# Attention with its head loops written out, one head's modulation columns a phase earlier, and all transposes of a step between two halves of the next projection

## The chip, the cores and the metric

The kernel runs on one core of a Trainium2 chip. The metric is the device time of one execution in microseconds (us), here the median of three executions: 3374.97 us before (3372.28 to 3377.22).

## What is computed

The reference is one inference step of a diffusion backbone: two layers over 128 context tokens and 1024 latent tokens of width 1024. Layer 0 mixes tokens by differential attention, layer 1 by pooling, and each layer ends in a mixture of 16 experts. The change lies in layer 0's attention:

```python
def diff_attention(q, k, v, lam):            # 8 heads, two halves of 64 each
    ...
    def block(qi):                           # 128 queries
        s = jnp.einsum('bqhcd,bkhcd->bhcqk', qi, k).astype(jnp.float32)
        p = jax.nn.softmax(s, axis=-1)
        a = p[:, :, 0] - lam * p[:, :, 1]
        return jnp.einsum('bhqk,bkhe->bqhe', a.astype(v.dtype), v)
```

Context queries see 128 context keys; latent queries see 1024 latent and 128 cached keys (KEYS = 1152), with rotary positions. Before it stands the modulation: SiLU of the condition times `w_mod`, whose last four of six parts the attention stage computes on the side.

## The kernel before

`attention` has one block of code per engine: PE (TensorE), ACT (ScalarE), DVE (VectorE) and SP, which issues the loads and stores. Each is a list written in the order in which it runs, and semaphores tie the lists together. There are eight heads (H = 8) and nine query tiles of 128 rows (TT = 9; tile 8, called LAST, holds the context).

A **prologue** projects head 0. Then come seven **phases** h = 0 to 6: phase h attends with head h while PE projects head h + 1. Phases 0 to 5 run in a `Fori` loop of three passes with two phases each, so their semaphore targets are computed in registers; phase 6 (`more=False`) is written out after the loop. Head 7 is a written-out **tail** without projection.

A phase has nine **steps**, one per query tile n. PE's pieces in a step are:

- `scores(h, n, s)`, L771: six matmuls for each half s into banks 0 to 2 and 3 to 5 (two for tile 8).
- `turn_a_next(h, n-1, i)`, L783: nine 128x128 transposes of the last tile's probabilities, in three groups i of 4, 4 and 1, all into bank 6. Groups 1 and 2 wait (PT_ok) until ACT has evacuated the group before.
- `part(h+1, n, i)`, L730: the next head's projection into bank 7, 24 matmuls in four parts of six. Part 0 waits for v_done, ACT's evacuation (`values`) of the tile before.
- `turn_next(h, n)`, L747 and L751: two transposes of rotated q and k into bank 0.
- `times_v_next(h, n-1)`, L799: 18 matmuls of probabilities and values.

DVE's pieces are `rotate` (L1047 to L1058; L1041 and L1042 for tile 8), `row_max` of each half (L1091), `modulate` (L1084: one chunk of a head's share of the modulation), `difference` (L1098 to L1102: the two exponentials made into one), and `low` (L1070 and L1073: the low parts of q and k, which frees bank 0). ACT's are `values` (L905), `exp` of each half (L928; L932 for tile 8), `aT_out` (L938, the evacuations of the transposes), `high` (L917 and L919) and `o_out_of` (L945). `scores(h, n, 0)` waits for lo_ok, the end of the last tile's `low`.

Each new head's weights are split into a high part by ACT (`split_high`, L955) and a low part by DVE (`split_low`, L1108), four pieces each. After a phase's last tile, `sums` on PE (L825) reduces the modulation and `mod_columns` on DVE (L1121) writes the columns out. The second half's scores of the next phase wait for that (modc_done), since both use bank 4.

In the tail ACT and DVE also split the output weights (`wo_high` L962, `wo_low` L1114). Three of their eight rows are loaded ahead, the other five by SP as the splits free their places. SP works its list in order: `load_mod` (L643, waits for `modulate`), stores (L710), then these loads (L669).

The loop around the phases, as each engine has it (here PE, L871):

```python
with pe.Fori(0, LEFT // 2) as i:
    phase(i * 2, 0, True)
    phase(i * 2 + 1, 1, True)
phase(H - 2, 0, False)
```

## Time and profile before

| | before |
|---|---|
| median of three runs | 3374.97 us |
| the profiled execution's own time | 3376.99 us |
| its span, first to last instruction | 3375.2 us |
| PE busy | 3185.0 us (94%) |
| DVE busy | 1311.7 us (39%) |
| ACT busy | 816.9 us (24%) |
| prologue's first projection | 72.7 us |
| phase 0's first scores | 122.9 us |
| tail's first scores | 750.5 us |
| last matmul of attention | 818.9 us |

The page gives shares over the whole span, most of which is the experts' matmuls; attention is its first quarter. There the timeline shows what each engine does and what ended its idle time (in square brackets), the windows show the busy time and the granted PE clock of a stretch (1.00 is 2.4 GHz, 0.50 is 1.2 GHz), and the waits sum up who waited for whom. PE is the matmul engine, PEld its weight loads.

### The profile page before, as it was taken

How to read it: one execution, taken by the hardware profiler on the slowest of the kernel's cores; microseconds unless marked ns; L12 is line 12 of the kernel's file. 1: busy time of each engine (PE TensorE's matmuls, PEld its weight loads, DVE VectorE, ACT ScalarE, POOL GpSimd, SP SyncE). 2: the span in 40 equal slices, each digit the busy share in tenths (PEclk: the TensorE clock that was granted, in tenths of full speed). 3: DMA queues.
4: the chain of work that ended last, by engine and by line, in shares of the span. 5: the costliest groups of instructions: out<-in, count | busy, mean ns of one | idle time of the engine just before them, and what ended most of it. 6: DMA issues, size and time to landing. Idle time of an engine off the chain costs nothing. (4 is left out here: it accounts for less than half of the span.)

```text
span 3375.2 us, 59325 instructions
## 1 busy us (share of the span) xinstructions
PE 3185.0 (94%) x23722; PEld 3060.0 (91%) x23722; DVE 1311.7 (39%) x2889; ACT 816.9 (24%) x1961; POOL 286.2 (8%) x396
## 2 busy tenths in 40 slices
PE   6999999997989999999999998979999999999994
PEld 3898989986879999999999998879999999999994
DVE  5787878888563232223222323672100110001002
ACT  3455555555321111111111111521111111111111
POOL 2000000000100000100010001300010001000102
PEclk8999999998979999999999999879999999999997
DMA  6111111113458897888789877678778877887773
GB/s 224 37 52 53 54 52 55 51 34 102 169 198 309 304 309 259 307 305 307 258 306 311 303 259 170 195 253 281 246 265 294 288 248 262 295 288 250 261 260 125
DMA packets 427071, 725.80 MB, mean 215 GB/s; under 512 B 22277, under 2 KB 346278, under 8 KB 426822
## 3 DMA queue, kind: packets, MB, share of 16 engines
q1 hardware_dynamic: 411364, 685.14, 59.0%
q0 software_dynamic: 15200, 38.94, 5.0%
q8 instruction: 71, 1.16, 0.1%
q14 instruction: 50, 0.41, 0.0%
q10 hardware_dynamic: 386, 0.15, 0.0%
HBM read 675.91 MB, written 48.26 MB: 215 GB/s over the span
## 5 line engine op out<-in xcount | busy, mean ns | idle before, releaser
L1987 PE MATMUL bank<-ex_xT,ring 128*128 128x144 f32 x11264 | 1393.3, 287 | 16.3 <-DVE ex_xT L2071 8.5
L1987 PEld LDWEIGHTS bank<-ex_xT,ring 128*128 128x128 f32 x11264 | 1386.6, 191 | 24.1 <-issue 14.8
L2009 PE MATMUL bank<-ex_hid,ring 128*128 128x144 f32 x5632 | 699.9, 287 | 0.0
L2009 PEld LDWEIGHTS bank<-ex_hid,ring 128*128 128x128 f32 x5632 | 692.9, 190 | 0.1
L2124 DVE TENSOR_TENSOR ex_hid<-ex_ge,bank 128x432 f32<-128x432 f32 (+1 forms) x128 | 72.5, 567 | 1178.6 <-PE bank L1987 1178.6
L2037 ACT ACTIVATE ex_ge<-bank 128x432 f32<-128x432 f32 (+1 forms) x128 | 64.0, 500 | 1156.9 <-PE bank L1987 1156.9
L2045 ACT ACTIVATE ex_yT<-bank,modc 128x128 f32<-128x128 f32 x256 | 95.2, 372 | 751.3 <-PE bank L2009 751.3
L730 PE MATMUL bank<-whh,hTh 128*128 128x384 f32 x576 | 215.4, 374 | 16.7 <-DVE whl L1108 13.6
L2141 DVE TENSOR_SCALAR ex_yeC<-bank,valC 128x128 f32<-128x128 f32 x32 | 11.2, 351 | 507.2 <-PE bank L2025 507.2
L730 PE MATMUL bank<-whh,hTl 128*128 128x384 f32 x576 | 195.5, 339 | 0.0
L730 PE MATMUL bank<-whl,hTh 128*128 128x384 f32 x576 | 194.9, 338 | 0.0
L771 PE MATMUL bank<-qk 128*128 128x384 f32 (+1 forms) x800 | 163.9, 351 | 22.5 <-ACT P L928 13.6
L1933 POOL DMA_INDIRECT xres_lat<-ex_ye,ex_si x32 | 52.2, 1631 | 1557.7 <-ACT ex_ye L2051 1557.7
L1091 DVE TENSOR_REDUCE nm<-bank 128x1 f32<-128x1152 f32 x144 | 172.9, 1234 | 14.2 <-PE bank L771 14.1
L771 PEld LDWEIGHTS bank<-qk 128*128 128x128 f32 x800 | 139.7, 194 | 38.3 <-ACT P L928 16.3
L928 ACT ACTIVATE P<-bank,nm 128x1152 f32<-128x1152 f32 x126 | 154.1, 1223 | 42.2 <-DVE nm L1091 40.8
L799 PE MATMUL bank<-V,PT 128*128 128x128 f32 x1168 | 150.7, 281 | 4.7 <-ACT PT L938 4.6
L799 PEld LDWEIGHTS bank<-V,PT 128*128 128x128 f32 x1168 | 138.6, 193 | 15.3 <-ACT PT L938 8.4
L730 PEld LDWEIGHTS bank<-whh,hTh 128*128 128x128 f32 x576 | 110.5, 192 | 20.4 <-DVE whl L1108 8.3
L2085 DVE SCALAR_TENSOR_TENSOR ex_macc<-ex_wm,silu,ex_macc 128x384 f32<-128x384 f32 x210 | 120.2, 614 | 2.1
L938 ACT ACTIVATE PT<-bank 128x512 f32<-128x512 f32 (+1 forms) x200 | 97.1, 485 | 83.1 <-PE bank L783 83.0
L730 PEld LDWEIGHTS bank<-whl,hTh 128*128 128x128 f32 x576 | 110.5, 192 | 0.0
(302 smaller groups left out, 3010.2 us busy)
## 6 DMA issues: line engine op xcount, KB each, us to landing
ring<-in_expert_w_gate SPq DMA_DIRECT2D x96, 1536.0 KB, 8.8
ring<-in_expert_w_up SPq DMA_DIRECT2D x96, 1536.0 KB, 12.5
ring<-in_expert_w_down SPq DMA_DIRECT2D x96, 1536.0 KB, 12.2
ring<-in_expert_w_gate SPq DMA_DIRECT2D x32, 1024.0 KB, 6.3
ring<-in_expert_w_up SPq DMA_DIRECT2D x32, 1024.0 KB, 8.8
ring<-in_expert_w_down SPq DMA_DIRECT2D x32, 1024.0 KB, 18.7
ex_wm<-in_w_mod SPq DMA_DIRECT2D x16, 1536.0 KB, 10.5
wmA<-in_w_mod SPq DMA_DIRECT2D x64, 256.0 KB
```

What stands on the lines that cost most here:

```text
L730: last = nc.tensor.matmul(bank[:, b, 0:3 * VD], x[:, c, t * P:(t + 1) * P], y[:, c], start=(n == 0), stop=(n == 3 * DC - 1))
L771: last = nc.tensor.matmul(bank[:, 3 * s + b, 0:width], q[:, s, m, n * P:(n + 1) * P], k[:, par, s, k0:k0 + width], start=(m == 0), stop=(m ...
L799: last = nc.tensor.matmul(bank[:, b, 0:VD], PT[:, i * P:(i + 1) * P], V[:, par, j], start=(i == 0), stop=(i == len(tiles) - 1))
L928: nc.scalar.activation(dst[:, 0:KEYS].rearrange("p (b n) -> p b n", b=3), bank[:, 3 * s:3 * s + 3, 0:384], ACT.Exp, bias=nm[:, s:s + 1], a ...
L938: nc.scalar.activation(PT[:, lo:hi], bank[:, 6, 0:hi - lo], ACT.Copy).then_inc(S["PT_ok"], 1)
L1091: nc.vector.tensor_reduce(nm[:, s:s + 1], src, AX.XY if n < LAST else AX.X, ALU.max, negate=True).then_inc(S["mx_done"], 1)
L1987: last = nc.tensor.matmul(bank[:, banks[j % 2], f * CAP:(f + 1) * CAP], wv[:, c, f * P:(f + 1) * P], xT[:, c], start=(c == 0), stop=(c == ...
L2009: last = nc.tensor.matmul(bank[:, YB[m // 3], (m % 3) * CAP:(m % 3 + 1) * CAP], wv[:, q, m * P:(m + 1) * P], hid[:, f], start=(f == 0), st ...
L2037: nc.scalar.activation(ge[:, j % 2, 0:nf * CAP], bank[:, GB[j % 2], 0:nf * CAP], ACT.Silu).then_inc(S["silu_ok"], 1)
L2045: nc.scalar.activation(yT[:, m, 0:P], src[:, 0:P], ACT.Copy, scale=gate[:, 0:1])
L2085: last = (nc.vector.scalar_tensor_tensor(dst, wm[:, c], k, dst, ALU.mult, ALU.add) if c else nc.vector.tensor_scalar(dst, wm[:, c], k, Non ...
L2124: nc.vector.tensor_tensor(hid[:, PIECE0[j]:PIECE0[j] + nf].rearrange("p f s -> p (f s)"), ge[:, j % 2, 0:n], bank[:, UB[j % 2], 0:n], ALU. ...
```

## The change

The change has five parts.

1. The `Fori` loops go: the six phases are written out on all four engines, with constant semaphore targets.
2. In a step PE runs two parts of the projection, then all three groups of transposes in a row, into banks 6, 2 and 1, then `turn_next`, the other two parts, and `times_v_next` last. Group 1 now waits for the first `exp` of the step (which frees banks 0 to 2) instead of an evacuation. ACT runs both `exp` first and the three evacuations after them; in step 8 the second `exp` stays behind the evacuations.
3. The modulation runs a head earlier: `modulate`, `load_mod`, `sums` and `mod_columns` of head 0 move into the prologue, head h + 1's into phase h, and the tail has none.
4. At a phase's end DVE's first `split_low` goes ahead of the last `difference`, and ACT's evacuation for tile 8 ahead of the split of the weights.
5. In the prologue the last tile's projection is cut in two around the transposes of the tile before, and head 1's first part moves behind phase 0's first scores.

```diff
+                A_BANKS = (6, 2, 1)
...
@@ sync
-                        load_mod(h, True)
+                        load_mod(h + 1, more)
...
+                    load_mod(0, True)
                     store_kv(0, 0)
...
-                    load_mod(H - 1, False)
@@ tensor
-                    def turn_a(h, n, i, p0):
+                    def turn_a(h, n, i, p0, b=6):
                         if i == 0:
                             pe.wait_ge(S["a_done"], TT * h + n + 2)
-                        else:
+                        elif b == 6:
                             pe.wait_ge(S["PT_ok"], NT_A * h + 3 * n + i)
...
                         if i == 0:
                             pe.wait_ge(S["o_evac"], TT * h + n + 1)
-                        turn_a(h, n, i, P0[:, n % 2])
+                        elif i == 1:
+                            pe.wait_ge(S["exp_done"], 2 * TT * h + 2 * n + 5)
+                        turn_a(h, n, i, P0[:, n % 2], A_BANKS[i])
...
-                        for i in range(1, 4):
+                        for i in range(1 if h else 0, 4):
                             part(h + 1, 0, i)
                         for n in range(1, TT):
                             scores(h, n, 0, par, True)
                             scores(h, n, 1, par, True)
-                            turn_a_next(h, n - 1, 0)
                             part(h + 1, n, 0)
-                            turn_a_next(h, n - 1, 1)
                             part(h + 1, n, 1)
+                            for i in range(3):
+                                turn_a_next(h, n - 1, i)
                             turn_next(h, n)
-                            turn_a_next(h, n - 1, 2)
                             part(h + 1, n, 2)
+                            part(h + 1, n, 3)
                             if n < LAST:
                                 times_v_next(h, n - 1, par)
-                            part(h + 1, n, 3)
...
-                        sums(h)
+                        sums(h + 1)
...
-                        qkv(0, t, 6 + t % 2)
+                        cut = 3 * DC if t < LAST else 3 * DC // 2
+                        qkv(0, t, 6 + t % 2, 0, cut)
...
                         turn(0, t, t % 2)
+                        if t == LAST:
+                            qkv(0, t, 6 + t % 2, cut)
...
-                    part(1, 0, 0)
-
-                    with pe.Fori(0, LEFT // 2) as i:
-                        phase(i * 2, 0, True)
-                        phase(i * 2 + 1, 1, True)
+                    sums(0)
+
+                    for h in range(LEFT):
+                        phase(h, h % 2, True)
...
-                        if n == TT:
-                            sums(h)
@@ scalar
                             if n:
                                 values(h + 1, n - 1, 7, 1 - par)
-                                aT_out(h, n - 1, 0)
                             exp(h, n, 0, P0[:, n % 2])
+                            if n < LAST:
+                                exp(h, n, 1, P0[:, n % 2])
                             if n:
-                                aT_out(h, n - 1, 1)
-                            exp(h, n, 1, P0[:, n % 2])
-                            if n == LAST and more:
-                                split_high(h + 2, 0)
+                                for i in range(3):
+                                    aT_out(h, n - 1, i, A_BANKS[i])
+                            if n == LAST:
+                                exp(h, n, 1, P0[:, n % 2])
+                                if more:
+                                    split_high(h + 2, 0)
                             if n:
-                                aT_out(h, n - 1, 2)
                                 high(h + 1, n, 0, 1 - par)
...
                         o_out_of(h, LAST - 1, 6)
+                        aT_out(h, LAST, 0)
                         if more:
                             high(h + 2, 0, KC_BANK, par)
-                            split_high(h + 2, 1)
-                        aT_out(h, LAST, 0)
...
@@ vector
                             row_max(h, n, 1)
                             if n < DC:
-                                modulate(h, n)
+                                modulate(h + 1, n)
+                            elif more:
+                                split_low(h + 2, 0)
                             difference(h, n, P0[:, n % 2])
...
-                        if more:
-                            split_low(h + 2, 0)
...
-                        mod_columns(h)
+                        mod_columns(h + 1)
...
                         rotate(0, t, 6 + t % 2)
+                        if t < DC:
+                            modulate(0, t)
                         low(0, t, t % 2, 0)
...
+                    mod_columns(0)
...
-                        if n < DC:
-                            modulate(h, n)
```

How the change moves instructions shows best at three places. First ACT in a step in the middle of a phase (P is the pair of exponentials, numbered 685 and 686; PT holds the evacuated transposes; qk is what `high` writes). Before:

```order
L938 ACTIVATE PT<-bank 128x512
L923 REGISTER_ALU
L928 ACTIVATE P_685,ssum<-bank,nm 128x1152
L936 REGISTER_ALU
L938 ACTIVATE PT<-bank 128x512
L923 REGISTER_ALU
L926 REGISTER_ALU
L928 ACTIVATE P_686,ssum<-bank,nm 128x1152
L936 REGISTER_ALU
L938 ACTIVATE PT<-bank 128x128
L910 REGISTER_ALU
L917 ACTIVATE qk<-bank 64x2x128
```

and with the change:

```order
L905 ACTIVATE V<-bank 128x128
L928 ACTIVATE P_685,ssum<-bank,nm 128x1152
L928 ACTIVATE P_686,ssum<-bank,nm 128x1152
L938 ACTIVATE PT<-bank 128x512 x2
L938 ACTIVATE PT<-bank 128x128
L917 ACTIVATE qk<-bank 64x2x128
```

The two exponentials now follow each other, all three evacuations come after them, and the register operations are gone.

Second DVE at a phase's end, from the last tile's maxima to its rotation (whl are the low weights of the head after next). Before:

```order
L1091 TENSOR_REDUCE nm<-bank 128x1 x2
L1096 REGISTER_ALU
L1098 RECIPROCAL rec<-ssum 128x2
L1099 SCALAR_TENSOR_TENSOR cneg<-rec,ssum,nlam 128x1
L1102 SCALAR_TENSOR_TENSOR P_685<-P_686,cneg,P_685 128x128
L1107 ISA
L1108 TENSOR_TENSOR whl<-wraw,whh 128x768
L1036 REGISTER_ALU
L1041 TENSOR_SCALAR rot<-bank 128x128
```

and with the change (lines from here on are one lower):

```order
L1107 TENSOR_TENSOR whl<-wraw,whh 128x768
L1097 RECIPROCAL rec<-ssum 128x2
L1098 SCALAR_TENSOR_TENSOR cneg<-rec,ssum,nlam 128x1
L1101 SCALAR_TENSOR_TENSOR P_685<-P_686,cneg,P_685 128x128
L1040 TENSOR_SCALAR rot<-bank 128x128
```

The split of the weights, which waits for ACT's high part, stands ahead of the difference and the rotation instead of between them.

Third SP in the tail (wmA is the modulation's weight, wraw the place for the output weights). Before:

```order
L665 DMA heads_lat<-ot 128x8x128
L665 DMA heads_ctx<-ot 128x128
L643 DMA wmA<-in_w_mod 128x512 x6
L710 DMA heads_lat<-ot 128x2x128
L669 DMA wraw<-in_attn_wo 128x1024 x5
```

and with the change:

```order
L666 DMA heads_lat<-ot 128x8x128
L666 DMA heads_ctx<-ot 128x128
L710 DMA heads_lat<-ot 128x2x128
L670 DMA wraw<-in_attn_wo 128x1024 x5
```

The six loads of the modulation's weight, each of which waits for DVE, no longer stand ahead of the output weights.

## Rows read from the trace of the kernel before

**Rows 1.** Windows: stretch, length, busy (count) of PE PEld DVE ACT POOL, PEclk, DMA.

```profile
199.19:229.14 29.95, 28.07 (x181) 25.52 (x180) 23.49 (x48) 17.45 (x43) 0.00 (x0) 1.00 0.35 100
287.80:321.04 33.24, 29.14 (x182) 27.23 (x181) 23.58 (x48) 17.56 (x43) 0.00 (x0) 0.95 0.32 91
468.38:503.03 34.65, 29.90 (x181) 27.73 (x180) 23.58 (x48) 17.45 (x43) 0.00 (x0) 0.90 0.32 88
321.04:350.41 29.37, 29.37 (x196) 27.93 (x195) 25.10 (x45) 16.38 (x39) 0.00 (x0) 1.00 0.09 28
771.88:785.42 13.54, 11.18 (x81) 10.18 (x80) 13.40 (x17) 9.44 (x18) 0.00 (x0) 1.00 0.13 41
785.42:801.27 15.85, 7.47 (x43) 7.11 (x41) 8.84 (x11) 5.64 (x10) 0.00 (x0) 0.68 0.37 125
801.27:807.11 5.84, 5.60 (x42) 5.11 (x41) 4.84 (x7) 5.00 (x10) 0.00 (x0) 1.00 0.32 90
```

**Rows 2.** Waits, phases 0 to 6: who waited <- for whom: us, times, longest.

```profile
PEld bank L771 <- DVE qk L1073: 9.4, 42, 0.2
...
PE bank L771 <- issue: 7.2, 3, 3.7
...
PEld bank L783 <- ACT PT L938: 2.0, 7, 0.3
```

**Rows 3.** Timeline of DVE in one step of phase 2 (start, length, instruction, idle before).

```profile
341.99 2.62 DVE L1091 TENSOR_REDUCE nm<-bank 128x1 f32<-128x1152 f32 x2
344.53 1.41 DVE L1084 SCALAR_TENSOR_TENSOR acc<-wmA,silu,acc 128x512 f32<-128x512 f32 x2
346.99 0.17 DVE L1098 RECIPROCAL rec<-ssum 128x2 f32<-128x2 f32 x1 [1.06 <-ACT P L928]
...
348.90 0.42 DVE L1070 TENSOR_TENSOR qk<-bank,qk 64x256 fp32r<-64x256 f32 x1
```

**Rows 4.** Timeline of ACT in the same step.

```profile
345.64 1.23 ACT L928 ACTIVATE P<-bank,nm 128x1152 f32<-128x1152 f32 x1
...
346.99 0.38 ACT L917 ACTIVATE qk<-bank 64x256 fp32r<-64x256 f32 x1
...
348.05 0.27 ACT L919 ACTIVATE qk<-bank 64x128 fp32r<-64x128 f32 x1
```

**Rows 5.** Timeline of PE at the loop's second return, phases 3 to 4.

```profile
484.94 4.20 PE L771 MATMUL bank<-qk 128*128 128x384 f32 x12 [3.67 <-issue]
492.29 2.24 PE L771 MATMUL bank<-qk 128*128 128x384 f32 x12
```

**Rows 6.** Timelines of PE, ACT and DVE in step 8 of phase 0.

```profile
202.30 0.60 ACT L938 ACTIVATE PT<-bank 128x512 f32<-128x512 f32 x1 [1.00 <-PE bank L783]
...
203.14 0.84 ACT L955 ACTIVATE whh<-wraw 128x768 fp32r<-128x768 f32 x1
...
204.02 0.96 DVE L1108 TENSOR_TENSOR whl<-wraw,whh 128x768 fp32r<-128x768 f32 x1
205.77 0.29 DVE L1041 TENSOR_SCALAR rot<-bank 128x128 f32<-128x128 f32 x1 [0.79 <-PE bank L730]
...
206.46 0.27 PE L747 MATMUL bank<-ident,rot 128*128 128x128 f32 x1
```

**Rows 7.** Timelines of SP's queue and of ACT in the tail.

```profile
755.28 31.72 SPq L643 DMA_DIRECT2D wmA<-in_w_mod  x6
...
787.53 22.30 SPq L669 DMA_DIRECT2D wraw<-in_attn_wo  x5
...
792.97 1.06 ACT L962 ACTIVATE woh<-wraw 128x1024 fp32r<-128x1024 f32 x1 [8.11 <-DMA wraw<-in_attn_wo]
```

**Rows 8.** Timelines of PE and DVE at the end of the prologue.

```profile
120.81 0.66 PE L730 MATMUL bank<-whh,hTh 128*128 128x384 f32 x1 [5.61 <-DVE whl L1108]
...
124.73 1.36 DVE L1091 TENSOR_REDUCE nm<-bank 128x1 f32<-128x1152 f32 x1 [2.33 <-PE bank L771]
```

**Rows 9.** DMA queues in phase 6, 663.1 to 750.5: packets, MB, share.

```profile
q8 instruction: 5, 0.08, 0.4%
```

More of the change, by code:

```diff
@@ L696, in _ @@
                     load_kc(1)
+                    load_mod(0, True)
                     store_kv(0, 0)
-                    with sp.Fori(0, LEFT // 2) as i:
-                        phase(i * 2, 0, True)
-                        phase(i * 2 + 1, 1, True)
+                    for h in range(LEFT):
+                        phase(h, h % 2, True)
                     sp.wait_ge(S["w_lo"], 4 * H)
@@ L782, in turn_a @@
                         for j in range(*tiles):
-                            last = nc.tensor.transpose(bank[:, 6, (j - tiles[0]) * P:(j - tiles[0] + 1) * P],
+                            last = nc.tensor.transpose(bank[:, b, (j - tiles[0]) * P:(j - tiles[0] + 1) * P],
                                                        p0[:, j * P:(j + 1) * P], ident[:])
@@ L868, in _ @@
                     turn(1, 0, KC_BANK)
-                    part(1, 0, 0)
-                    with pe.Fori(0, LEFT // 2) as i:
-                        phase(i * 2, 0, True)
-                        phase(i * 2 + 1, 1, True)
+                    sums(0)
+                    for h in range(LEFT):
+                        phase(h, h % 2, True)
                     phase(H - 2, 0, False)
@@ L933, in exp, with aT_out @@
                                                  accum_out=ssum[:, n % 2, s:s + 1]).then_inc(S["exp_done"], 1)
-                    def aT_out(h, n, i):
+                    def aT_out(h, n, i, b=6):
                         act.wait_ge(S["aT_mm"], NT_A * h + 3 * n + i + 1)
                         lo, hi = ((0, 512), (512, 1024), (1024, KEYS))[i] if n < LAST else (0, N_CTX)
-                        nc.scalar.activation(PT[:, lo:hi], bank[:, 6, 0:hi - lo], ACT.Copy).then_inc(S["PT_ok"], 1)
+                        nc.scalar.activation(PT[:, lo:hi], bank[:, b, 0:hi - lo], ACT.Copy).then_inc(S["PT_ok"], 1)
                     def o_out_of(h, m, b):
@@ L983, in phase @@
                         o_out_of(h, LAST - 1, 6)
+                        aT_out(h, LAST, 0)
                         if more:
                             high(h + 2, 0, KC_BANK, par)
-                            split_high(h + 2, 1)
-                        aT_out(h, LAST, 0)
-                        if more:
-                            split_high(h + 2, 2)
-                            split_high(h + 2, 3)
+                            for i in range(1, 4):
+                                split_high(h + 2, i)
                         o_out_of(h, LAST, 6)
@@ L1004, in _ @@
                         split_high(1, i)
-                    with act.Fori(0, LEFT // 2) as i:
-                        phase(i * 2, 0, True)
-                        phase(i * 2 + 1, 1, True)
+                    for h in range(LEFT):
+                        phase(h, h % 2, True)
                     phase(H - 2, 0, False)
@@ L1117, in mod_columns @@
                     def mod_columns(h):
-                        dve.wait_ge(S["modcol_mm"], h + 2)
+                        dve.wait_ge(S["modcol_mm"], h + 1)
                         first, n = 2 * DC + MA // P * h, MA // P
@@ L1138, in phase @@
                                 low(h + 1, n, 0, 1 - par)
-                        if more:
-                            split_low(h + 2, 0)
                         rotate(h + 1, LAST, 7)
@@ L1161, in _ @@
                         split_low(1, i)
-                    with dve.Fori(0, LEFT // 2) as i:
-                        phase(i * 2, 0, True)
-                        phase(i * 2 + 1, 1, True)
+                    mod_columns(0)
+                    for h in range(LEFT):
+                        phase(h, h % 2, True)
                     phase(H - 2, 0, False)
```

3 lines of the change are left out of this document (removed).

## The prediction

> **What bounds the kernel now.** I read the page first for where attention lies, then windows by stretch, then the waits and the timelines inside a step. The chip ends when PE ends, and in attention PE is nearly always busy: in the three steps from 321.04 us to 350.41 us PE is busy for 29.37 of 29.37 us, 9.79 us a step [rows 1]. Such a row hides one thing. A weight load counts as PE's work only while it runs, and the waits show that the first weight load of the scores waits about 0.22 us for DVE's `low`, 42 times, 9.4 us in all [rows 2]. So a step is tied to a chain through ACT and DVE that is as long as PE's own work.
>
> Outside the steps there are four places with real idle time. Every return of the loop: "issue" ends PE's wait there, 7.2 us in three waits, the longest 3.7 us [rows 2]. The end of the prologue: 5.61 us until a weight is split [rows 8]. Every phase's end, where DVE's list is the longest. And the tail, where one step took 15.85 us and its neighbour 5.84 us [rows 1].
>
> **The loops written out.** From the last step of a phase to step 2 of the next took 29.95 us where the loop ran on. At its two returns it took 33.24 and 34.65 us [rows 1]. The excess is 3.29 + 4.70 = 8.0 us. Part of it is the wait itself. Part is PE's clock: after the second return's 3.67 us the twelve scores took 4.20 us, and 2.24 us one step later [rows 5], and the mean granted clock of the two stretches is 0.95 and 0.90 instead of 1.00 [rows 1]. With no branch the whole excess goes: **-8.0 us**. If a cause other than the branch is behind it, nothing goes; the first is nearer, as the wait comes only where the loop returns.
>
> **The step.** No work is removed, so the gain is the wait at its start. In the step in rows 3 and 4, the first maxima end at 341.99 + 2.62/2 = 343.3. Today ACT evacuates a group of transposes before each exponential, and the second exponential starts at 345.64 and ends at 346.87 [rows 4]. With both in a row the second starts at about 343.3 + 1.2 = 344.55 and ends at 345.8. DVE is through with `modulate` at 344.53 + 1.41 = 345.94 [rows 3], so `difference` starts at about 346.0 instead of 346.99, and the 1.06 us for which it waits today are gone [rows 3]. The three evacuations now follow, and `high` starts where it does today, near 346.9, since the same ACT work lies before it; it ends at 348.05 + 0.27 = 348.32 [rows 4]. `low` then starts at about 348.35 instead of 348.90 [rows 3]: 0.55 us earlier, while PE's wait is only 0.22. So PE becomes the bound of the step, and the wait vanishes: up to -9.4 us. I take 0.19 us a step, as some of the first weight load is never hidden: 42 x 0.19 = **-8.0 us**, with bounds of 0 (the chain finds another link) and -9.4.
>
> Bringing the transposes together gains nothing by itself. The rows show that a transposing load waited for an evacuation only 2.0 us in seven phases [rows 2]. The Trainium skill, Perfetto Trace Analysis, section Matmuls, says that independent groups should rotate through banks, so that the evacuation of one runs beside the next group. By that rule three banks instead of one are worth at most those 2.0 us, and the sum would be 3348. Seven waits in seven phases are one to a phase; I place them in step 1, whose end DVE's chain sets anyway (below), so I count zero.
>
> **The phase's end.** Here the change costs. In step 8, counted from its first scores at 199.19, where the first stretch begins [rows 1], the transposes now come only after the scores (0.7 us), a wait for v_done (estimated at 0.2) and twelve projections (2.1, as rows 5 show 2.24 for twelve of their size with the last one's tail): near 3.0. The first group is through at 3.6. One evacuation with the exponential behind it takes ACT 203.14 - 202.30 = 0.84 us today [rows 6]; two more evacuations, a full and a quarter one, are estimated at 0.7 from that row's 0.60. So ACT splits the high weights from about 5.1; today that starts at 203.14, so 3.95 [rows 6]. DVE's low split starts 0.88 us after ACT's (203.14 and 204.02), so now at 6.0, takes 0.96, and the difference now stands behind it (0.7 us): the rotation of the last tile starts at 7.65 instead of 205.77 - 199.19 = 6.58 [rows 6]. PE's transposes of that rotation come 0.69 us after it (205.77 and 206.46): 8.35 instead of 7.27. Today DVE waits there 0.79 us for PE [rows 6]; now PE has done four value tiles by 7.3 and waits 1.05 us. Behind it stand the other value tiles, `sums`, head h + 2's keys and the weight splits, all as long as before. Moving ACT's last evacuation forward gives back 0.6 us of a later PE wait, but the next phase's first maxima hang on DVE's list, not on PE. I take +1.05 us at each of six boundaries (phase 6 has no split): **+6.3 us**. Bounds: 0, if this hides behind the last tile, and 4.70 each, the dearer return, if the clock falls too.
>
> Steps 0 and 1 keep their length. In step 1 PE now waits for v_done before both parts instead of after the first transposes, but DVE's chain from the first maxima to `low` sets that step's end in both orders.
>
> **The prologue.** `modulate` adds two instructions of 1.41 us in all [rows 3] per tile between `rotate` and `low`, where DVE waits for ACT's `high`; a tile's 24 matmuls take PE about 4.4 us at the rate of rows 5 and DVE's own work there is about 2.8, so I count it as hidden; uncovered, eight would cost 11.3 us. Today PE waits 5.61 us for the first weight split, multiplies at low clock, and only then does its scores; DVE waits 2.33 us for them after the splits [rows 8]. Now the scores come before that part, and DVE's maxima can start when its splits and the 0.2 us of columns are done, near 122.7 instead of 124.73: **-2.0 us**, bounds -2.3 and, uncovered, +11.3.
>
> **The tail.** SP's list holds six loads of the modulation's weight that wait for DVE, from 755.28 over 31.72 us, and the output weights only after them, at 787.53 [rows 7]. ACT stands 8.11 us for the first [rows 7], PE with it, and the clock falls: 15.85 us with a mean clock of 0.68 [rows 1]. Without `modulate` in the tail this load leaves when its place is free, about 773, and lands 792.97 - 787.53 = 5.4 us later, 5 us before ACT wants it. The step falls to 5.84 us: -10.0. The two steps before it take 13.54 us [rows 1], as DVE is their bound with maxima, difference, output split and 1.41 us of `modulate`; without that they take 5.84 each: -1.9. At the end DVE is up to 1.41 us earlier and `sums` is gone; I take -1.1. **-13.0 us**, bounds -1.9 and -14.
>
> **The sum** is -8.0 - 8.0 + 6.3 - 2.0 - 13.0 = -24.7 us against the profiled execution's 3376.99: 3352.3. That execution lies 2.0 us above the median of the three runs, so I predict **3350 us**. A difference below 0.2%, 6.7 us, can't be told from none.
>
> **Rivals.** *The steps stay bound by the chain* (12%): `high` still follows the same ACT work, and if it and not `difference` holds `low`, the 8.0 us stay: 3358. Against it: `low` follows `difference` at once in rows 3. *The phase's end costs nothing* (9%): 3344. For it speaks that the last tile's PE work is small, against it the walk above. *The clock falls at the phases' ends* (7%): PE idles there at three places within a few us, and a fall costs about 4.20 - 2.24 = 2.0 us [rows 5]; six make +12: 3362. *The output weights still come late* (3%): they would cost about 10 again: 3360. *Slower, written-out code stalls PE* (3%): the code of a phase comes in five blocks [rows 9], 35 in seven phases; if each made PE wait as at a loop's return, 3.2 us, they would add 112 us: 3462. It decides from 0.9 us a block, 31.4 us in all. Against it: phase 6 and the tail are written out already, fetch their blocks, and no wait on "issue" outside the three returns stands in rows 2. *Slower, the bunched transposes lower the clock* (2%): a fall in each of 42 steps costs 2.0 us, 84 in all: 3434. In the rows the clock is 1.00 through steps with eleven transposes in four places [rows 1]. The Trainium skill, TensorE: Matmul & The Clock Gate, Part 4, says that transposes don't count as PE activity in the same way; by that rule the bunches are where the clock would fall. No run here shows eleven in a row.
>
> **The numbers.** My forecast has 64%. Its own range from the bounds is 3345 to 3355. The range that holds eight in ten takes in the rivals from 3344 to 3362 and some of the bounds around them: 3341 to 3364. Faster by more than 0.2% is everything below 3368: all but the two slower rivals (5%) and 3% for several mishaps together. So faster 0.92, the same 0.03, slower 0.05.
>
> **What would show it.** In the changed trace: no wait on "issue" of 3 us between phases; a middle step of about 9.6 us, without waits of the scores for `low`; a wait of PE for DVE's last rotation of about 1 us in six phases; output weights asked for some 22 us after the tail's first scores and no wait of ACT for them, and tail steps of 5.84 us. The forecast is wrong if the step stays at 9.78, if a phase's end grows by more than 2 us, or if the matmuls after it run at 1.2 GHz.

## The result, and the profile after

The changed kernel takes **3338.73 us** (median of four executions, 3336.80 to 3340.28), the kernel before in the same session 3374.08 us (3372.28 to 3377.22): a ratio of 0.9894, 95% interval 0.9877 to 0.9911, 35.4 us less. The forecast was 3350 us with a range of 3341 to 3364. The sign was right and the time lies just below the range. The gain is 35 us where 25 were forecast, so most of this section asks where the other 10 come from.

The profiled execution took 3336.80 us, its span is 3334.8. The windows of the changed kernel, with the columns of [rows 1]: three phase ends (from a phase's last step to step 2 of the next; the second and third are those where the loop returned), three middle steps of phase 2, and of the tail the two steps before step 6, then step 6.

```profile
198.00:228.85 30.85, 27.34 (x183) 25.99 (x182) 23.09 (x49) 17.58 (x44) 0.00 (x0) 1.00 0.34 96
285.77:316.65 30.88, 27.37 (x183) 26.00 (x182) 23.09 (x49) 17.58 (x44) 0.00 (x0) 1.00 0.34 97
461.37:492.25 30.88, 27.37 (x183) 26.00 (x182) 23.09 (x49) 17.58 (x44) 0.00 (x0) 1.00 0.34 96
326.10:354.58 28.48, 28.48 (x198) 28.37 (x197) 25.27 (x46) 16.29 (x39) 0.00 (x0) 1.00 0.10 29
757.44:769.10 11.66, 11.19 (x81) 10.20 (x80) 10.65 (x13) 9.98 (x19) 0.00 (x0) 1.00 0.34 101
769.10:774.94 5.84, 5.61 (x43) 5.11 (x41) 5.47 (x7) 5.00 (x10) 0.00 (x0) 1.00 0.31 94
```

Against [rows 1], every phase end now takes the same 30.88 us: less than at the two returns (33.24 and 34.65) and 0.93 more than at the others (29.95). A middle step takes 28.48 / 3 = 9.49 us instead of 9.79. The tail's step 6 fell from 15.85 to 5.84, the two before it from 13.54 to 11.66.

The waits of PE in phases 0 to 6 of the changed kernel (us, times, longest):

```profile
PEld bank L730 <- ACT V L905: 11.5, 13, 1.5
...
PE bank L771 <- issue: 8.5, 7, 1.2
PEld bank L747 <- DVE rot L1041: 5.9, 6, 1.0
...
PEld bank L783 <- ACT P L928: 1.2, 6, 0.2
```

Of [rows 2], the 42 waits of the scores for `low` are gone, and so are the 3 us at the returns. The wait on issue that remains is another one: seven times at most 1.2 us, once a phase, at the second half's scores, which wait for `mod_columns`. New are six waits of about 1 us for the last rotation, as forecast. The waits of the projection for ACT's values have grown, which was not forecast: in the kernel before they were 6.3 us in 13 waits, the longest 0.6; now one in each step 1 is near 1.5. The transposes' waits for an exponential (last line) are small.

One middle step, DVE first, then ACT's three evacuations, then PE from the transposes on:

```profile
339.48 1.41 DVE L1083 SCALAR_TENSOR_TENSOR acc<-wmA,silu,acc 128x512 f32<-128x512 f32 x2
340.94 0.17 DVE L1097 RECIPROCAL rec<-ssum 128x2 f32<-128x2 f32 x1
...
344.45 0.29 DVE L1072 TENSOR_TENSOR qk<-bank,qk 64x128 fp32r<-64x128 f32 x1
```

```profile
340.81 1.24 ACT L938 ACTIVATE PT<-bank 128x512 f32<-128x512 f32 x3
```

```profile
339.87 1.15 PE L783 MATMUL bank<-ident,P 128*128 128x128 f32 x9
340.86 0.27 PE L747 MATMUL bank<-ident,rot 128*128 128x128 f32 x1
340.96 0.27 PE L751 MATMUL bank<-ident,rot 128*128 128x128 f32 x1
340.99 0.42 PE L730 MATMUL bank<-whh,hTh 128*128 128x384 f32 x1
341.25 0.34 PE L730 MATMUL bank<-whl,hTh 128*128 128x384 f32 x1
341.43 0.34 PE L730 MATMUL bank<-whh,hTl 128*128 128x384 f32 x1
...
343.16 2.17 PE L801 MATMUL bank<-V,PT 128*128 128x128 f32 x18
345.09 0.77 PE L771 MATMUL bank<-qk 128*128 128x384 f32 x3
```

`difference` follows `modulate` at once (the 1.06 us of [rows 3] are gone), `low` ends at 344.45 + 0.29 = 344.74, and the scores start at 345.09: 0.35 us of room, so PE is the bound. The step fell by 0.30 us, though, and the wait for `low` explains only part of it. The rest shows in the same step of the kernel before:

```profile
346.83 0.29 ACT L938 ACTIVATE PT<-bank 128x128 f32<-128x128 f32 x1
347.18 2.08 PEld L799 LDWEIGHTS bank<-V,PT 128*128 128x128 f32 x18
347.19 2.27 PE L799 MATMUL bank<-V,PT 128*128 128x128 f32 x18
```

There `times_v` waits too. ACT's third evacuation ends at 346.83 + 0.29 = 347.12, and the first weight load of the values starts at 347.18, 0.15 us after the one before it has ended. The 18 matmuls then take 2.27 us; in the changed kernel the evacuations end at 340.81 + 1.24 = 342.05, `times_v` starts 1.1 us later, and the same 18 take 2.17. Neither the busy time nor the list of waits shows this loss: a matmul is recorded 0.34 us long while the next one starts 0.17 us after it, so PE looks busy throughout. In the list of waits that weight load has only 15 entries (8.4 us, the longest 1.0), nearly all at phase ends; most of the waits in the middle steps are too short for it.

It can be measured from one start to the next. Usual are 0.173 us from a 384-wide matmul to the next, 0.109 from a transpose and 0.112 from a value matmul: 9.45 us a step. What the 42 middle steps lose beyond that, in us a step:

| place | before | changed |
|---|---|---|
| the scores' start (the wait for `low`) | 0.18 | 0.00 |
| the first value matmuls (the wait for the third evacuation) | 0.10 | -0.01 |
| everything else | 0.06 | 0.04 |
| the step | 9.79 | 9.49 |

Changes from one kind of work to another cost next to nothing. The first projection after the transposes takes 341.25 - 340.99 = 0.26 us to the start of the next instead of 0.17, but the transpose ahead of it took only 340.99 - 340.96 = 0.03 instead of 0.11: together 0.29 instead of 0.28.

In the tail SP asks for the output weights 22.5 us after the first scores (736.00), and ACT meets no wait for them:

```profile
758.53 23.62 SPq L670 DMA_DIRECT2D wraw<-in_attn_wo  x5
```

At the prologue's end PE's idle time is smaller but its clock is lower (windows of 15 us, the changed kernel, then the kernel before):

```profile
117.00:132.00 15.00, 11.44 (x50) 10.90 (x50) 12.51 (x23) 7.81 (x16) 0.00 (x0) 0.66 0.30 87
```

```profile
117.00:132.00 15.00, 10.61 (x52) 10.22 (x52) 11.77 (x21) 6.51 (x12) 0.00 (x0) 0.77 0.20 56
```

DVE's first maxima start 1.65 us earlier, counted from the first projection (123.88 - 73.51 against 124.73 - 72.71). But the first tile's whole projection now stands behind the scores, and DVE's rotation waits for it:

```profile
131.86 0.42 DVE L1046 TENSOR_TENSOR m<-bank,ctab 128x256 f32<-128x256 f32 x1 [0.88 <-PE bank L730]
```

**The ledger** of the two profiled executions, worked out from the starts of scores and projections in both traces, in us:

| place | forecast | measured |
|---|---|---|
| six phase ends (loops and split together) | -8.0 + 6.3 = -1.7 | 187.7 to 185.2: -2.5 |
| 42 middle steps | -8.0 | 411.1 to 398.5: -12.6 |
| first projection to step 2 of phase 0 | -2.0 | 67.8 to 67.5: -0.3 |
| tail | -13.0 | 68.4 to 55.2: -13.2 |
| before the first projection, and phase 6's last step | 0 | +0.9 |
| after attention's last matmul | 0 | 2556.3 to 2543.6: -12.7 |
| sum | -24.7 | -40.4 |

This execution of the kernel before was one of its slower ones (2.9 us above the session's median), the changed kernel's was 1.9 below its own; that is nearly all of the difference between 40.4 and 35.4. A third of the gain lies in stages whose code the change does not touch.

The untouched stages differ mainly at two places. The first is about 23 us after attention, in 57 matmuls; the second is the pooling stage, from its first matmul to the second layer's experts. Windows of the kernel before, then of the changed kernel:

```profile
841.57:853.90 12.33, 12.33 (x57) 10.57 (x57) 3.74 (x4) 2.30 (x3) 2.59 (x4) 0.72 0.34 129
853.90:2108.84 1254.94, 1217.79 (x9498) 1190.53 (x9497) 408.98 (x1002) 172.63 (x442) 113.50 (x156) 0.98 0.81 273
2108.84:2245.80 136.96, 106.65 (x642) 97.22 (x642) 93.70 (x236) 60.38 (x111) 32.91 (x45) 0.79 0.71 223
```

```profile
813.77:822.97 9.20, 9.20 (x57) 8.05 (x57) 3.74 (x4) 2.30 (x3) 2.59 (x4) 1.00 0.49 173
822.97:2077.05 1254.08, 1216.98 (x9498) 1189.68 (x9497) 409.05 (x1002) 172.64 (x442) 113.70 (x156) 0.98 0.81 273
2077.05:2206.47 129.42, 103.18 (x641) 94.06 (x642) 93.59 (x236) 60.49 (x111) 33.36 (x45) 0.82 0.74 234
```

The 57 matmuls take 12.33 us at a mean clock of 0.72 and 9.20 at 1.00: 3.1 us that are clock alone. The first layer's experts between take 0.9 less and the second layer's, at the end, 1.1. The pooling stage takes 7.5 us less. What starts it are loads of `pr_xt`, which SP issues at 2108.80 in the kernel before; ACT's first work on them (before, then changed, where SP issues at 2077.01):

```profile
2115.30 1.06 ACT L2380 ACTIVATE pr_sq<-pr_xt 128x1024 f32<-128x1024 f32 x1 [21.02 <-DMA pr_xt<-xres_lat]
```

```profile
2080.39 1.06 ACT L2377 ACTIVATE pr_sq<-pr_xt 128x1024 f32<-128x1024 f32 x1 [17.92 <-DMA pr_xt<-xres_lat]
```

That is 6.50 us from the issue against 3.38. In the kernel before, the DMA queues of just this stretch hold one packet of code, in the changed kernel none (2108.80 to 2115.30):

```profile
q1 hardware_dynamic: 376, 1.38, 82.9%
q8 instruction: 1, 0.02, 1.0%
```

The code is not left out in the changed kernel, it comes later: the next packet of that queue starts 15.49 us after the issue, and in the 200 us from the issue on both kernels fetch ten.

### The profile page after: what moved, and what is told of

It reads as the page before. It is cut to its first block and busy times, and to the rows that moved or that the text cites. A ratio compares the mean times of both kernels' runs of the same rounds, so it can differ in the third digit from the quotient of the medians.

```text
span 3334.8 us, 57904 instructions
## 1 busy us (share of the span) xinstructions
PE 3156.5 (95%) x23722; PEld 3058.4 (92%) x23722; DVE 1313.2 (39%) x2889; ACT 816.2 (24%) x1961; POOL 286.4 (9%) x396
## 5 line engine op out<-in xcount | busy, mean ns | idle before, releaser
L730 PE MATMUL bank<-whh,hTh 128*128 128x384 f32 x576 | 202.0, 351 | 16.6 <-ACT V L905 8.6
L730 PEld LDWEIGHTS bank<-whh,hTl 128*128 128x128 f32 x576 | 109.2, 190 | 0.0
```

The lines of the kernel that those rows point to most:

```text
L730: last = nc.tensor.matmul(bank[:, b, 0:3 * VD], x[:, c, t * P:(t + 1) * P], y[:, c], start=(n == 0), stop=(n == 3 * DC - 1))
```

## The experiments

Each is told against the changed kernel's second run (below) or the kernel before, by stretches of its own profile. Middle steps and phase ends repeat to a few hundredths of a us where the clock is the same; prologue and tail vary by up to about 1 us. The median of the kernel before was 3374.3 to 3375.2 in these sessions, 3371.0 in the last.

**Both kernels once more.** No edit.

> The kernel before once more, for a second profile. Theory of chance (where the half-clock stretches fall in the later stages differs from one execution to the next): from attention's last matmul to the end not 2556.3 us again but off by several us, with attention itself at 818.9 within 0.5. Theory of a cause in the change: 2556 again within 1.5 us.

> The changed kernel once more, for a second profile and a timing in the same job. Theory of chance: from attention's last matmul to the end several us off the 2543.6 of its first profile. Theory of a cause in the change: 2544 again within 1.5 us. Attention's last matmul near 791 in both, its middle steps 9.49, its phase ends 30.88.

The kernel before took 3373.49 us, the changed one 3337.81 (ratio 0.9891, 0.9876 to 0.9906). From attention's last matmul to the end: 2552.3 and 2543.6 us. The changed kernel repeats to 0.1 us, so its shorter later stages are no chance of one execution. The kernel before is 4.0 below its first profile there, 3.7 of it in the pooling stage (133.28 instead of 136.95), and its attention was 3.9 longer, not within 0.5: its returns took 34.24 and 34.49, a third end 30.92, its tail 1.2 more. So of the first pair's 12.7 us, 8.7 to 12.7 belong to the change, and the rest to the kernel before, whose pooling stage varies from one execution to the next; its 57 matmuls took 12.3 us both times.

**The loops written out, alone** (PE's list; the other three engines' alike).

```diff
-                    with pe.Fori(0, LEFT // 2) as i:
-                        phase(i * 2, 0, True)
-                        phase(i * 2 + 1, 1, True)
+                    for h in range(LEFT):
+                        phase(h, h % 2, True)
```

> The kernel before with its six phases written out and nothing else. The step of the theory on trial (the branch back is the whole cost): the two stretches from the last step of a phase to step 2 of the next that took 33.24 and 34.65 us fall to 29.95 like the others, the waits on issue of 3 us go, attention ends 8.0 us earlier, about 3366 us. Rival (written-out code costs time in fetching): the middle steps go from 9.78 to the 9.84 that phase 6 showed, 30 steps or more by 0.06, so 2 us of the 8 are given back, about 3368. From attention's last matmul to the end of the span I expect 2556 us as before, if later stages depend on their own code alone.

Measured 3363.44 us, 11.8 less than before (0.9966, 0.9952 to 0.9979). Windows of its end at the first return, and of three middle steps:

```profile
289.74:319.60 29.86, 28.04 (x181) 25.54 (x181) 23.47 (x48) 17.54 (x43) 0.00 (x0) 1.00 0.35 100
329.46:359.02 29.56, 29.56 (x195) 27.90 (x196) 25.24 (x45) 16.41 (x39) 0.00 (x0) 1.00 0.11 28
```

Both returns fell to 29.86, 8.2 us in all, and the middle step grew to 9.86, 36 x 0.08 = 2.9 us back: the numbers of theory and rival both hold. That the 2.9 us are fetching, as the rival has it, is not shown. They lie at the scores' start, where the weight load's wait is 0.29 us instead of 0.22 and ends on issue, not on `low`. Attention's last matmul comes at 816.9 instead of 818.9, since the tail took 1.4 and the prologue 1 us more. The part nobody expected: from attention's last matmul to the end it took 2548.1 us. Its pooling stage took 129.69 like the changed kernel's, ACT starts 3.47 us after the first load, and no packet of code lies there. The 57 matmuls took 12.31, as before.

**The modulation a head earlier, alone** (`modulate`, `load_mod`, `sums`, `mod_columns` as in the change; loops and steps as before).

> The kernel before with its modulation a head earlier and nothing else (loops kept, steps in the old order). Predicted terms: the tail, from head 7's first scores to the last matmul, falls from 68.4 to about 55.4 us; the phases stay at 88.5 to 92.5; the prologue does not grow by more than 1 us. Attention ends about 13 us earlier. On the later stages: if the changed kernel's 12.7 us there (2556.3 us before, 2543.6 changed, from attention's last matmul to the end) come from how the tail ends, this run shows them too (2544, time 3349); if they are chance of the single profiled execution or come from elsewhere, it lies near 2550 to 2556, time 3357 to 3361.

Measured 3358.94 us (0.9954, 0.9941 to 0.9968). The tail took 54.87 us, 13.5 less, and from the first projection to step 2 67.9 against 67.8, so the prologue hides its 11.3 us of `modulate`. The later stages took 2549.0, with the packet of code in the pooling stage's first loads (4.71 us to ACT's start). How the tail ends is not the cause of the packet.

**A loop again, in the changed kernel** (phases 1 to 4; PE's list, the other three engines' alike).

```diff
-                    for h in range(LEFT):
-                        phase(h, h % 2, True)
+                    phase(0, 0, True)
+                    with pe.Fori(0, 2) as i:
+                        phase(i * 2 + 1, 1, True)
+                        phase(i * 2 + 2, 0, True)
+                    phase(5, 1, True)
```

> The changed kernel with phases 1 to 4 in a loop of two passes again. Attention: the one return inside (phase 2 to 3) costs 3.3 to 4.8 us, the middle steps of the loop may be a few hundredths shorter or longer. Later stages, theory that a fetch of code follows the loop: a 16 KB instruction packet falls again into the first 2.5 us of the pooling stage's first loads, its first ACT instruction starts 4.7 to 6.5 us after the first load is issued instead of 3.3 to 3.6, and from attention's last matmul to the end takes 2548 to 2552 us instead of 2544 to 2546; time about 3346. Rival (where the fetch falls depends on the length of the code, not on the loop): 3.3 to 3.6 and 2544 to 2546 stay, time about 3342.

Measured 3342.83 us (0.9908, 0.9893 to 0.9923), about 5 more than the changed kernel. The one return made its phase end 33.33 us, 2.4 more, less than expected. The packet is back, and with it the late start (SP issues at 2081.05; the queues are those of 2081.05 to 2086.43):

```profile
q1 hardware_dynamic: 331, 1.20, 81.2%
q8 instruction: 1, 0.02, 1.1%
```

```profile
2086.43 1.06 ACT L2389 ACTIVATE pr_sq<-pr_xt 128x1024 f32<-128x1024 f32 x1 [19.88 <-DMA pr_xt<-xres_lat]
```

Pooling took 132.97 us, the later stages 2549.0. Over all kernels run: with a loop (the kernel before twice, the modulation alone, this one) the packet is there, ACT starts 4.71 to 6.50 us after the issue, and the stage takes 131.4 to 137.0; in the ten written out it is not, 3.28 to 3.78, and 129.4 to 129.9. So packet, late start and loop go together in all 14 profiles. That the loop is the cause is not shown, for the length of the code changes with it: three phases of code in the kernel before, five here, seven written out. In the written-out kernels the packet starts 14.3 to 15.6 us after the issue instead of 1.7 to 2.5, so the place in the code where a fetch falls remains a rival, and this run, which changes both, can't decide.

**PE's pieces back in their old places,** exponentials in a row, three banks.

```diff
-                            part(h + 1, n, 0)
-                            part(h + 1, n, 1)
-                            for i in range(3):
-                                turn_a_next(h, n - 1, i)
+                            turn_a_next(h, n - 1, 0)
+                            part(h + 1, n, 0)
+                            turn_a_next(h, n - 1, 1)
+                            part(h + 1, n, 1)
...
```

> The changed kernel with PE's pieces of a step back in their old places (a group of transposes before the first, the second and the third part of the projection, times_v between the third and the fourth), the exponentials still in a row and the three groups still in three banks. Prediction's own step (the gain was the wait at the step's start, and joining the pieces is worth nothing): a middle step stays at 9.49 us. Theory now (PE loses time at each change from one kind of work to the next, and the joined order has six instead of ten): the step goes to 9.6 to 9.75 us with no wait of the scores for low, 42 steps, 5 to 11 us slower than the changed kernel.

Measured 3370.93 us, 33 more than the changed kernel; a middle step 10.14 us. Both numbers expected missed, since a wait came that neither had: the second group, in bank 2, now stands before the exponential that frees it.

```profile
PE bank L783 <- ACT P L929: 26.0, 49, 1.4
```

The 49 waits are 42 of 0.40 us, one in each middle step, and seven of 1.3 to 1.45 in the steps 1. The wait costs more than this idle time: from start to start the second group of transposes comes 0.62 us late in a middle step. Without that the step is 10.14 - 0.62 = 9.52, so the old order of PE's own work is only 0.03 longer than the joined one: the prediction's own step is nearly right here, and the theory of a price for each change of work is not.

**The exponentials apart,** the joined order kept.

```diff
+                            if n:
+                                aT_out(h, n - 1, 0, A_BANKS[0])
                             if n < LAST:
                                 exp(h, n, 1, P0[:, n % 2])
                             if n:
-                                for i in range(3):
+                                for i in range(1, 3):
                                     aT_out(h, n - 1, i, A_BANKS[i])
```

> The changed kernel with ACT's first evacuation of transposes between the two exponentials again, PE's joined order kept. If the chain through ACT and DVE has room enough, the step stays at 9.49. By the rows of the changed kernel it has about 0.3 us: the first group of transposes ends 5.2 us after the step's start, the second exponential would go from 4.0 to 5.8 and low's end with it by 1.5 us or so, so the step is 10.4 to 11 us and the kernel 40 to 60 us slower than the changed one; the joined transposes then need the exponentials in a row.

Measured 3374.43 us; a middle step 10.24, a little under what was expected. The scores wait for `low` again, 0.5 us of idle time each (0.76 from start to start, the whole growth of the step):

```profile
PE bank L771 <- DVE qk L1074: 24.5, 49, 0.5
```

So either half of the reorder alone makes a step of 10.14 or 10.24, longer than the 9.78 before; together they make 9.49.

**One run of the projection more** (part 3 behind `times_v` again).

```diff
-                            part(h + 1, n, 3)
                             if n < LAST:
                                 times_v_next(h, n - 1, par)
+                            part(h + 1, n, 3)
```

> The changed kernel with the projection's last part behind times_v again (six matmuls moved, one run of the projection more in a step, nothing else). Theory: the first matmul of a run of the projection that follows transposes or times_v takes 0.26 us from its start to the next one's, the others 0.17, so each run more costs about 0.09 us: middle step 9.57 instead of 9.49, 42 steps, 3.5 us. If only the waits mattered, it stays at 9.49.

Measured 3354.87 us, 17 more; a middle step 9.72. The theory (9.57) missed, and so did the step that stays at 9.49, since a wait came back: with six matmuls less ahead of it, `times_v` waits for an evacuation in each of the 42 middle steps.

```profile
PEld bank L801 <- ACT PT L938: 12.3, 42, 0.3
```

From start to start that wait costs 0.24 us a step, which is all of the growth, 9.72 - 9.49 = 0.23; the extra run costs nothing that can be seen. Most of the other 7 us lies in the phase ends, 31.8 instead of 30.9.

**The low split behind the difference again.**

```diff
-                            elif more:
-                                split_low(h + 2, 0)
                             difference(h, n, P0[:, n % 2])
+                            if n == LAST and more:
+                                split_low(h + 2, 0)
```

> The changed kernel with the first low split of the weights behind the last difference again, nothing else. Prediction's step (the split ahead of the difference delays the last rotation and DVE's list, 1.05 us a phase end): from the last step of a phase to step 2 of the next 30.88 goes to 29.9 to 30.3 at six ends, 4 to 6 us in all. Rival (PE's own order sets the end): 30.88 stays.

Measured 3332.61 us (0.9880, 0.9865 to 0.9895), 5.2 below the changed kernel. Its phase end:

```profile
284.46:314.58 30.12, 27.34 (x184) 25.96 (x182) 23.10 (x49) 17.57 (x44) 0.00 (x0) 1.00 0.35 99
```

0.75 us at each of six ends, 4.5 in all: the split's place was most of the 0.93. The other 0.19 lies in step 1 (11.17 us before, 11.36 in the changed kernel and here), where PE waits for the first tile's values.

**Three tries to beat it.** All keep that edit, and put the last tile's second exponential and the first high split ahead of the evacuations. The first also puts a phase's first rotation ahead of its first difference:

```diff
+                            if n == 0:
+                                rotate(h + 1, 0, 7)
                             difference(h, n, P0[:, n % 2])
```

> The changed kernel with the phase's end reordered: the last tile's second exponential and the first high split ahead of the evacuations, the first low split behind the difference, and after a phase's first tile its rotation ahead of the difference. If the three waits of PE at a phase's end (0.79 us for the last rotation, 1.18 for the second scores, 1.16 for the values of the first tile) hang on DVE's list as its timeline shows, the last and the first go: 30.88 goes to about 28.9 at six ends and the first phase gains 1 us, 12 to 13 us in all against the changed kernel. Rival (DVE's list is as long and the waits only move to the second scores): 30.88 falls by less than 1 us.

Measured 3333.50 us, 4.3 below the changed kernel where 12 to 13 were expected. The phase end is 29.62, 0.5 shorter than with the split alone; but the wait for the first values (1.16) turned into one of the transposes for an exponential, and from the first projection to step 2 phase 0 took 69.3 us instead of 67.5:

```profile
PE bank L771 <- issue: 1.2, 1, 1.2
PE bank L783 <- ACT P L928: 1.2, 1, 1.2
```

The second puts the first difference behind the next tile's first maxima instead.

> The changed kernel with the low split behind the last difference, the last tile's second exponential and the first high split ahead of the evacuations, and a phase's first difference behind the next tile's first maxima. Theory (PE's wait in step 1 only moved in the last version, to transposes that waited 1.17 us for an exponential, since the maxima stood behind the difference): the wait goes, from the last step of a phase to step 2 of the next takes 28.4 to 28.6 us instead of 29.62, the first phase's second step falls by 2 us against that version, the kernel takes about 3324 us. Rival (the chain through DVE's list only finds another link): 29.6 stays, 3331 us.

Measured 3333.46 us; the end is 29.62 again. The rival held: the 1.2 us became three waits, for the difference 0.3, an evacuation 0.3 and `low` 0.5. The third is the first without the rotation's edit in phase 0.

> The version whose phase ends took 29.62 us (second exponential, first high split and low split reordered, first rotation ahead of the first difference), but with the first phase in the changed kernel's order, since there the reorder cost 2 us: its steps 0 and 1 run at low clock, so the first difference was through long before the first rotation could start. Expected: from the first projection to step 2 of the first phase 67.2 us instead of 69.3, phase ends 29.62, attention ends near 783 us, time 3329 to 3332 us, so 6 to 9 us below the changed kernel's 3337.8. Rival: the 2 us come from something else in the reorder, 69.3 stays and 3333.5.

Measured 3332.05 us beside a kernel before of 3371.03 (0.9882, 0.9866 to 0.9899). It did what was expected: 67.5 us to step 2, ends of 29.62, attention's last matmul at 783.2, 3.0 before that of the version with the split alone (786.2). But its later stages took 2547.6 instead of 2544.1: the 57 matmuls took 12.31 us instead of 9.18. So it comes out level with that version. All four versions with the split's edit lie within 1.5 us of each other (ratios to the kernel before of 0.9879 to 0.9882), 4 to 6 us below the changed kernel, and are the best found.

## Why the prediction was right or wrong

**The sum** failed first: it ended with attention. Every later stage was taken to last as long as before, and no rival was given to them. The runs show 8.7 to 12.7 us there; without them the time would be 3347 to 3351 us, inside the range. The pooling stage's 3.7 to 7.5 go with a packet of code among its first loads, which the kernels with a loop have and the written-out ones don't; whether the loop or the length of the code places it is open. Some 3 us lie in the 57 matmuls after attention and are clock. They took 9.2, 10.7 or 12.3 us with the same code in different kernels; which edit sets it no run here isolates.

**"No work is removed, so the gain is the wait at its start"** is the step that failed inside attention. The wait at the start was right: 0.18 us a step went, where 0.19 was forecast, and the room of 0.35 us is close to the 0.55 - 0.22 worked out. But the step had a second wait, which the forecast put at nothing: `times_v` waited for ACT's third evacuation, 0.10 us a step, 42 x 0.10 = 4.2 us. In the new order it stands at the end of the step, 1.1 us behind the last evacuation, and that wait is gone; when it was moved ahead of part 3 again, the wait came back. So the term was 42 x 0.30 = 12.6 instead of 8.0, and the bound of 9.4, which knew the first wait only, was wrong. The forecast weighed the evacuations by the waits of the transposes alone ([rows 2], 2.0 us), and the 0.15 us of idle time at the values' weight load hardly show in such a list.

"Bringing the transposes together gains nothing by itself" was nearly right for PE's own work: 0.02 to 0.03 us a step, about 1 us in all. The Trainium skill, Perfetto Trace Analysis, section Matmuls, says that independent groups should rotate through banks so that an evacuation overlaps the next group. No run here has the three banks alone: with PE's old places the second bank cost 0.62 us a step, since its group stood before the exponential that frees it.

**The loops** were right: -8.0 forecast, -8.2 at the returns. What the term left out is the 0.08 us by which a middle step in the old order grows when it is written out; in the changed kernel all 42 steps take 9.49 and lose nothing at the scores' start, so it doesn't show.

**The phase's end** was right in the main: +1.05 forecast, +0.93 measured. The walk through step 8 held: the last rotation starts 7.68 us after the step's scores (293.45 - 285.77) where 7.65 was worked out, and PE waits 0.8 to 1.0 us for it. The split's place is worth 0.75, less than 1.05, and the sum comes close because step 1, which was to keep its length, grew by 0.19; that part is luck.

**The prologue** missed: -2.0 forecast, -0.3 measured. DVE's first maxima did come 1.65 us earlier and `modulate` is hidden. But the first tile's projection, all 24 matmuls of it, now stands between the scores and DVE's first rotation, which waits 0.88 us for it, and 15 us there ran at a mean clock of 0.66 instead of 0.77. The forecast had moved the work and left the clock as it was; how the loss splits between the two no run isolates.

**The tail** was right: -13.0 against -13.2, and -13.5 alone.

Attention as a whole gained 27.7 us where 24.7 were forecast. That this is so close is partly luck: the middle steps brought 4.6 more, the prologue 1.7 less.

**The rivals.** The clock did not fall in the steps: nine transposes in a row stand in stretches with a granted clock of 1.00. The Trainium skill, TensorE: Matmul & The Clock Gate, Part 4, says that transposes don't count as PE activity in the same way; by the trace nine of them, 1.15 us in a busy step, cost no clock. Written-out code brought no wait on issue at the changed kernel's returns or middle steps; the two instruction queues of the page carried 67 + 36 packets instead of 71 + 50. The old order has such a wait when it is written out: 0.29 us at the scores' weight load in the steps of the loops' experiment, and already in the written-out phase 6 of the kernel before (1.7 us in six waits). The forecast's reading, no wait on issue outside the three returns, left these out.

## What to carry to other kernels

On an engine that is the bound, compare the starts of the same instructions in both traces, not only busy time and listed waits: a wait of 0.15 us hardly shows in either and cost a third of what the reorder gained. And price a wait by the start-to-start time that it adds; the idle time alone was too small here (0.40 of 0.62 us). Two reorders can each lose alone and win together: the joined transposes need the exponentials in a row, and these need the transposes late. And a change's effect does not stop at its stage: compare the untouched stages of both traces as well before trusting a gain or a loss of a few us.

## What was not expected of the hardware

- In the kernels with a loop early in the program, 16 KB of code arrive 1300 us later among the first loads of the pooling stage, 1.7 to 2.5 us after the issue; ACT starts 4.7 to 6.5 us after the issue instead of 3.3 to 3.8, and the stage takes 1.5 to 7.6 us more. In the written-out kernels that queue's packet comes at 14.3 to 15.6 us. Whether the loop or the length of the code sets the place is open.
- The first matmul of a projection run after transposes takes 0.26 us to the next start, the following ones 0.17 to 0.18, but the transpose ahead of it takes 0.03 instead of 0.11. The sum is what it would be without a change of work, to 0.01 us.
- 0.15 us of idle time at a weight load made 18 matmuls last 2.27 us instead of 2.17, while PE was busy for 29.37 of 29.37 us.
- The same 57 matmuls after attention take 9.2 to 12.3 us, by their granted clock (0.72 to 1.00), in kernels that differ only before them.
